# Behind four norms, two weight panels meet tile 0's tokens before either meets tile 1's

### Which function is being tuned?

```python
for layer in range(2):
    mix = attention_layer(h)          # h @ w_in (1024 x 3072), heads, @ w_out (1024 x 1024)
    h = layer_norm(ALPHA * h + mix, ln1_g, ln1_b)
    h = layer_norm(ALPHA * h + jnp.square(jax.nn.relu(h @ w_up)) @ w_down, ln2_g, ln2_b)   # 1024 -> 4096 -> 1024
xn = rms_norm(h, l0_attn_norm)
proj = xn @ w_in_nsa                  # 1024 x 2560, and a narrow part for gates
...                                   # attention of three kinds, gathered experts, a second layer, a last norm
```

### What does the change do?

In the four turns behind a norm, panel 0 and then panel 1 are multiplied with tile 0's tokens, and then both with tile 1's (`project_pair`, `up_pair`); tile 1 is transposed inside panel 1's first pass, at k = 6, and the dummy matmuls of these turns are gone. ScalarE converts panel 1 earlier, behind the root of tile 1's variance. Of panel 1's low part GpSimd makes the first two quarters (`lower_second`) and VectorE the last two, after tile 1 is normalised. In the MLP the first hidden block is transposed inside the second panel's pass over tile 1, and the last down panel is multiplied with k outside and the two column halves inside. The loops of in1's projection and the first MLP round are written out. The diff, without the three new semaphores:

```diff
--- before.py
+++ after.py
@@ -306,6 +306,8 @@
 NEXT = [SCHEDULE[n + 1][1] if SCHEDULE[n + 1][0] == "dense" else f"mlp{SCHEDULE[n + 1][1]}" for n in TURNS]
 NORMED = [{"norm": SCHEDULE[n - 1][1], "heads": "heads"}.get(SCHEDULE[n - 1][0]) for n in TURNS]
 SKEWED = [norm is not None and norm[1] == ["ln"] for norm in NORMED]
+PAIRED = [norm not in (None, "heads") for norm in NORMED]
+POOLED = 2
 
 
 MEETS = [step in ("setup", "attend") for step, arg in SCHEDULE]
@@ -735,6 +740,41 @@
             def tokens(k, t):
                 return [a[:, k, t * P:(t + 1) * P] for a in (xT, xT_lo)]
 
+            def second_ready(first, k):
+                if k % (KT // CHUNKS) == 0:
+                    c = k * CHUNKS // KT
+                    if c < POOLED:
+                        pe.wait_ge(lo_by_pool, POOLED * sum(PAIRED[:turns]) + c + 1)
+                    else:
+                        pe.wait_ge(lo_ready, CHUNKS * (first + 1) + c + 1)
+
+            def project_pair(first, done):
+                parts = [(ring_hi[:, (first + u) % 2, :], ring_lo[:, (first + u) % 2, :]) for u in range(2)]
+                for u in range(2):
+                    pe.wait_ge(proj_read, 2 * (done + u) + 2)
+                    if u == 1:
+                        pe.wait_ge(down_read, 2 * TILES * sum(NORMED[m][0] == "mlp" for m in range(turns + 1) if PAIRED[m]) - 1)
+                    for k in range(KT):
+                        if u == 0:
+                            turned(0, k)
+                            if k % (KT // CHUNKS) == 0:
+                                pe.wait_ge(lo_ready, CHUNKS * first + k * CHUNKS // KT + 1)
+                        else:
+                            second_ready(first, k)
+                            if k == 6:
+                                transposed(turns, 1)
+                        last = three(ps[:, 2 * u, :], tokens(k, 0), [a[:, k * NC:(k + 1) * NC] for a in parts[u]],
+                                     k == 0, k == KT - 1)
+                    last.then_inc(proj_ready, 1)
+                for u in range(2):
+                    for k in range(KT):
+                        if u == 0:
+                            turned(1, k)
+                        last = three(ps[:, 2 * u + 1, :], tokens(k, 1), [a[:, k * NC:(k + 1) * NC] for a in parts[u]],
+                                     k == 0, k == KT - 1)
+                        if k % 4 == 3:
+                            last.then_inc(panel_used, 1)
+
             def project(first, split, count, done, begin=None):
 
                 def one(i2, u, leads=False, begin=None):
@@ -765,6 +805,11 @@
                                 begin.turn_qk(0, 1)
 
 
+                if PAIRED[turns]:
+                    project_pair(first, done)
+                    for u in range(2, count):
+                        one(0, u, begin=begin if u == count - 1 else None)
+                    return
                 one(0, 0, True)
                 if first == FIRST["in0"]:
                     pe.wait_ge(consts_landed, 16 * 4)
@@ -930,9 +975,34 @@
                         if k % 2 == 1:
                             last.then_inc(panel_used, 1)
 
-                up(0, leads=True)
-                turn_hidden(0)
-                up(1)
+                def up_pair():
+                    for rel in range(2):
+                        for k in range(KT):
+                            if rel == 0:
+                                turned(0, k)
+                                if k % (KT // CHUNKS) == 0:
+                                    split_step(0, 0, k * CHUNKS // KT)
+                            else:
+                                second_ready(first, k)
+                                if k == 6:
+                                    transposed(turns, 1)
+                            last = three(ps[:, 4 + rel, :], tokens(k, 0), [a[:, k * NC:(k + 1) * NC] for a in parts_of(rel)],
+                                         k == 0, k == KT - 1)
+                        last.then_inc(up_done, 1)
+                    for rel in range(2):
+                        for k in range(KT):
+                            if rel == 0:
+                                turned(1, k)
+                            elif k == 0:
+                                pe.wait_ge(lead_read, layer + 1)
+                            elif k == 4:
+                                turn_hidden(0)
+                            last = three(ps[:, 3 + rel, :], tokens(k, 1), [a[:, k * NC:(k + 1) * NC] for a in parts_of(rel)],
+                                         k == 0, k == KT - 1)
+                            if k % 4 == 3:
+                                last.then_inc(panel_used, 1)
+
+                up_pair()
                 down(0, 2, start=True)
                 with pe.Fori(1, MLP_CH - 2) as j:
                     turn_hidden(j)
@@ -961,13 +1031,16 @@
                         last = block(2 * MLP_CH - 2, hT[0], k, 1, n)
                     if k % 2 == 1:
                         last.then_inc(panel_used, 1)
-                for n in range(2):
-                    if n == 1 and SKEWED[turns + 1]:
+                for k in range(4):
+                    if k == 2 and SKEWED[turns + 1]:
                         transposed(turns + 1, 0)
-                    for k in range(4):
+                    for n in range(2):
                         last = block(2 * MLP_CH - 1, hT[1], k, 1, n, stop=k == 3)
-                    last.then_inc(down_done, 1)
-                pe.drain().then_inc(panel_used, 2)
+                        if k == 3:
+                            last.then_inc(down_done, 1)
+                    if k == 1:
+                        last.then_inc(panel_used, 1)
+                pe.drain().then_inc(panel_used, 1)
 
             def bank(key):
 
@@ -1338,8 +1411,10 @@
                 upper(first, 0, steps=range(early, CHUNKS))
                 if TURNED[call] == "o":
                     upper(first, 1)
-                if norm not in (None, "heads"):
-                    for _ in norm[1]:
+                if PAIRED[call]:
+                    norm_root(1, 1)
+                    upper(first, 1)
+                    if norm[1] == ["ln", "rms"]:
                         norm_root(1, 1)
                 copies(1)
                 if NEXT[call] == "nsa":
@@ -1351,13 +1426,15 @@
                     last.then_inc(xt_all_ready, 1)
 
             def evict_proj(first, count, done, begin=None):
-                def one(i, u, more=True):
+                def one(i, u, more=True, converted=False):
                     for t in range(TILES):
 
                         if t == 0:
                             apart(act, (proj_ready, i * 2 + (done + u + 1)))
                         else:
-                            if more:
+                            if converted:
+                                pass
+                            elif more:
                                 upper(first, u + 1, i * 2)
                             elif begin is not None:
                                 begin.evict_qk(0, 0)
@@ -1368,13 +1445,13 @@
                              ps[:, 2 * u + t, :]).then_inc(proj_read, 1)
 
                 pairs = (count - 1) // 2
-                if pairs > 1:
+                if pairs > 1 and not PAIRED[turns - 1]:
                     with act.Fori(0, pairs) as i:
                         for u in range(2):
                             one(i, u)
                 else:
                     for n in range(2 * pairs):
-                        one(n // 2, n % 2)
+                        one(n // 2, n % 2, converted=n == 0 and PAIRED[turns - 1])
                 for n in range(2 * pairs, count):
                     one(n // 2, n % 2, more=n + 1 < count)
 
@@ -1424,13 +1501,15 @@
             def mlp(layer):
                 base, first = MLP_CH * layer, FIRST[f"mlp{layer}"]
 
-                def relu(t, j, rel):
+                def relu(t, j, rel, at=None):
 
                     if t == 0:
                         act.wait_ge(up_done, j + (base + 1))
                     else:
                         act.wait_ge(panel_used, rel * 2 + (2 * (first + 1)))
-                    f(hb[:, t, :], ps[:, 4 + t, :], ACT.Relu)
+                    last = f(hb[:, t, :], ps[:, 4 + t if at is None else at, :], ACT.Relu)
+                    if at == 4 and t == 0:
+                        last.then_inc(lead_read, 1)
 
                 def square():
                     act.drain()
@@ -1441,11 +1520,16 @@
                     copy(to[:, 0], ps[:, 6:8, :].rearrange("p a (b c) -> p (a b) c", b=2))\
                         .then_inc(hidt_hi, 1)
 
-                relu(0, 0, 0)
-                upper(first, 1)
-                relu(1, 0, 0)
+                relu(0, 0, 0, at=4)
+                relu(1, 0, 0, at=3)
                 square()
-                with act.Fori(0, MLP_CH - 2) as j:
+                evict_hidden(0, hT[0])
+                relu(0, 1, 1, at=5)
+                upper(first, 2)
```

(30 more changed lines are left out.)

### Where does the old version spend its time?

How to read it: one execution, slowest core, us unless ns; L and a number is a source line. 1 busy time by engine, 2 the same in 40 slices (tenths; PEclk the granted TensorE clock), 3 DMA queues, 4 the chain that set the end, 5 groups by cost and what they waited for, 6 DMA issues and landing times.

```text
span 2332.6 us, 24219 instructions
## 1 busy us (share of the span) xinstructions
PE 2076.8 (89%) x7378; PEld 1198.3 (51%) x7378; DVE 1424.1 (61%) x2980; ACT 871.6 (37%) x2116; POOL 1017.5 (44%) x1104
## 2 busy tenths in 40 slices
PE   7989999999999987898978998886999998878776
PEld 6768877778868643453423443342445444222222
DVE  3674464554477579774576654476846558684445
ACT  3544444645434332652223252223325223222222
POOL 0200000100000047677467566556755756777774
PEclk9999999999999899999999999998999999999999
DMA  8435545155545679999999999999999999999997
GB/s 315 171 124 174 190 161 205 50 190 180 180 145 185 271 319 409 344 396 412 414 410 409 416 411 412 411 414 396 401 415 387 413 413 409 410 409 409 409 410 310
DMA packets 172558, 752.66 MB, mean 323 GB/s; under 512 B 19184, under 2 KB 19472, under 8 KB 152864
## 3 DMA queue, kind: packets, MB, share of 16 engines
q0 software_dynamic: 148640, 544.05, 58.9%
q1 hardware_dynamic: 22224, 198.37, 22.7%
q10 hardware_dynamic: 1584, 8.91, 1.0%
HBM read 750.18 MB, written 4.22 MB: 323 GB/s over the span
## 4 chain that ended last, share of the span: by engine, by line
PE 49%; DMA 19%; DVE 12%; POOL 9%; issue 8%; ACT 2%; DVEq 1%; POOLq 0%; ACTq 0%; SPq 0%
PE ps L998 13%; DMA Z<-v,experts 10%; PE ps L731 8%; PE ps L733 8%; PE ps L732 8%; DMA Z<-u,experts 7%; PE ps L1018 6%; DVE Z L2039 5%; POOL Z L2413 4%; POOL Z L2428 3%; POOL ring L2428 1%; DMA ring<-panels 1%; PE ps L1075 1%; DVE ring_lo L1850 1%; DMA ring<-v,experts 1%
## 5 line engine op out<-in xcount | busy, mean ns | idle before, releaser
L998 PE MATMUL ps<-Z 128*128 128x512 f32 x1792 | 853.7, 622 | 157.8 <-DMA Z<-v,experts 95.4
L2039 DVE CUSTOM_DVE_ANT_0 Z<-Z,ps 128x1024 f32<-128x1024 f32 x512 | 612.0, 1219 | 408.6 <-DMA Z<-u,experts 402.1
L998 PEld LDWEIGHTS ps<-Z 128*128 128x128 f32 x1792 | 335.8, 197 | 635.4 <-issue 393.6
L2413 POOL DMA_INDIRECT Z<-u,experts x512 | 489.7, 956 | 293.0 <-issue 138.1
L2428 POOL DMA_INDIRECT Z<-v,experts x448 | 430.8, 962 | 252.0 <-PE ps L998 145.9
L1850 DVE TENSOR_TENSOR ring_lo<-ring,ring_hi 128x1024 fp32r<-128x1024 f32 x212 | 247.9, 1221 | 195.8 <-ACT ring_hi L1311 195.5
L1470 ACT ACTIVATE hdot<-hdot 128x4 f32<-128x4 f32 x128 | 26.3, 205 | 655.5 <-DVE hdot L2039 655.3
L731 PE MATMUL ps<-ring_hi,xT_lo 128*128 128x512 f32 x592 | 237.9, 402 | 14.2 <-DVE xT_lo L1909 8.9
L1018 PE MATMUL ps<-ring,o 128*128 128x512 f32 x528 | 232.3, 593 | 1.4 <-ACT o L1498 1.4
L732 PE MATMUL ps<-ring_lo,xT 128*128 128x512 f32 x592 | 232.9, 393 | 0.0
L733 PE MATMUL ps<-ring_hi,xT 128*128 128x512 f32 x592 | 232.7, 393 | 0.0
(11 more groups left out here) (285 smaller groups left out, 2152.0 us busy)
## 6 DMA issues: line engine op xcount, KB each, us to landing
ring<-panels SPq DMA_DIRECT2D x106, 1024.0 KB, 5.0
ring<-panels SPq DMA_DIRECT2D x37, 2048.0 KB, 10.4
Z<-u,experts POOLq DMA_INDIRECT x512, 12.1
Z<-v,experts POOLq DMA_INDIRECT x448, 12.8
Z<-panels SPq DMA_DIRECT2D x3, 2048.0 KB, 21.8
gain<-gains ACTq DMA_DIRECT2D x4, 1024.0 KB, 4.7
bias_lines<-bias_line POOLq DMA_DIRECT2D x1, 3072.0 KB, 13.8
gain<-gains ACTq DMA_DIRECT2D x5, 512.0 KB, 6.8
```

What stands on the lines that cost most here:

```text
L998: last = mm(ps[:, c, :], diag[s], vrow[s][:, c * NC:(c + 1) * NC], start=slot == 0, stop=slot == SLOTS - 1 or n == SUMMED[-1] - 1)
L2039: v.tensor_tensor_reduce(out=row, in0=row, in1=dotted, scale=1.0, scalar=0.0, op0=ALU.mult, op1=ALU.add, accum_out=hdot[:, t, slot:slot + 1])\
L2413: g.indirect_dma_start(out=urow[s], out_offset=None, in_=(u0, u1)[layer], in_offset=bass.IndirectOffsetOnAxis(ap=experts[:, t, slot:slot + ...
```

### How long did it take before?

| | |
|---|---|
| time, median of 3 runs | 2331.86 us (2328.55 to 2335.62) |
| the profiled execution | 2334.23 us, span 2332.6 us |
| PE busy | 2076.8 us, 89% of the span |
| DVE (VectorE) busy | 1424.1 us, 61% |
| ACT (ScalarE) busy | 871.6 us, 37% |
| POOL (GpSimd) busy | 1017.5 us, 44% |

### What was expected?

TensorE was taken to set the pace where the change acts, waiting for VectorE. Gains of 4.8 us (mlp0, mlp1), less 1.3 (in1), plus 2 (nsa) made 5.5 us, giving 2326.4 us; predicted 2326.5 us, range 2319 to 2335.

### Faster or slower?

The kernel now needs 0.55% more time.

The changed kernel takes 2344.41 us (median of 6 runs, 2342.27 to 2348.83) against 2331.23 us before (6 runs, 2328.55 to 2337.14): a ratio of 1.0055, 95% interval 1.0044 to 1.0065. It is 13 us slower; 5 us faster was forecast, and the range ended at 2335.

What follows compares the result with a forecast made beforehand.

Steps and rivals of the forecast that it cites:

- a delay of TensorE: In mlp0 and mlp1, TensorE stalls about 1.2 us for panel 1's low part, at some 2 us per quarter panel.
- the way to the other side: GpSimd slower or slowing VectorE, 2 us more per norm; late residual 2.8 us; lower clock before nsa; about 2336 us; slower 0.12.
- mlp0 (forecast -2.4): Ahead of and in mlp0: 3.7 us gap less 1 transposes, plus 1.8, less 1.2 stalls, less 0.9: 2.4 us gained.
- in1's turn without its start (-1.5): At in1, 1.5 us gained the same way as in the MLPs, before charging the later residual.
- mlp1 (-2.4): At mlp1, the same gain as at mlp0, 2.4 us; together 4.8 us.
- nsa (-2): Ahead of nsa, TensorE gets some 2.8 us of useful work in while waiting for VectorE; about 2 us gained.
- The late residual ahead of in1: At the MLP's end, VectorE's residual starts twelve matmuls later, 2.8 us, moving all that follows; net loss 1.3 us.

### Why was the prediction wrong?

**The main cause.** GpSimd's subtractions stop VectorE in the norm that TensorE waits for. In each of the four turns, where a norm stands ahead of a projection, two of VectorE's instructions with two inputs in SBUF take some 2.1 and 2.3 us in place of 0.16 us, because GpSimd's two subtractions of 128x1024 words run then: 4.0 us per turn, 16 us in all. The new order gains some 2 us per turn, and a later residual ahead of in1 costs 2.9 us; what is left of the three is a loss of 10.7 us up to the end of nsa's projection in the traces, and of 13 us in the medians. With zeros written by GpSimd in place of the subtractions, and nothing else altered, the kernel took 2326.09 us in place of 2344.41; with two useless subtractions added to the kernel before at the same moments, that kernel rose from 2331.29 to 2351.55 us; with fills of zeros that kept GpSimd busy for 3.73 us there, it stayed at 2332.82 us.

VectorE's reciprocal, with one input, was not held: it took 0.15 us at 161.70 us, while the first subtraction ran. The two multiplications went from 0.16 us to 2.09 and 2.25 us beside the subtractions, and the second ended with the second subtraction (at 166.35 and 166.34 us). GpSimd's memset, whose record names no input, held nothing: beside it both stayed at 0.16 us.

**The step that failed.** The prediction took the mean of a smaller GpSimd operation (612 ns for 128x256), scaled it to 2 us for a quarter panel (the shortest in the trace took 2.37 us), and charged that only as a delay of TensorE, 1.2 us in a turn. What the subtraction costs VectorE was put at nothing in the sum, without a reason; it stood only in the way to the other side, at 2 us per norm, and that way's 2336 us lay outside the range given. Measured, it is 4 us per norm, and the third and fourth quarters, which VectorE makes behind the norm, move with it. That turned a gain of some 2 us per turn into a loss of some 2 us, in each of the four.

The price could be read in the trace of the kernel before. Far behind the four turns, at 760.82 us, a multiplication of VectorE with 128x4 words takes 0.61 us beside a copy of GpSimd that takes 0.62 us, and 0.16 us everywhere else in that stage. Its record shows no wait.

**What held.** The totals of the other terms came out close to the sum. With the subtractions replaced by zeros, the stretches between the square roots of the norms changed by -2.5 us for mlp0 (forecast -2.4), -2.0 for in1's turn without its start (-1.5), -2.4 for mlp1 (-2.4) and -2.1 for nsa (-2). The late residual ahead of in1 cost 2.9 us (2.8 forecast): the MLP's end now finishes both halves of tile 1 together, so VectorE starts twelve matmuls later. That kernel's 2326.09 us is near the forecast 2326.5 us, so the forecast described the change without its contention. That it meets it so closely is in part luck: the sum charged 1.2 us of waits for GpSimd in a turn, which this kernel does not have, and in their place TensorE waits 0.69 us for VectorE's third quarter ahead of mlp0. The residual's 2.9 us are in the changed kernel too; with the old order put back there the trace gave them back, while the time went only to 2343.42 us, within the spread.

**The clock.** The prediction's way to the other side had a lower clock after the wait ahead of nsa, and that was right in kind: in the changed kernel TensorE waited 6.12 us there and ran at a granted clock of 0.52 from 701 to 707 us. But the kernel before has 0.73 in its wait there (684 to 690 us), and the kernel with zeros also waits, 5.09 us, and has 0.64 from 684 to 690 us, and it is the fastest of the three; this is not the main cause.

### What carries over to other kernels?

Before work goes to an idle engine, ask which instructions of the others run at that moment and whether they hold each other up. Here each GpSimd subtraction of 128x1024 words from SBUF held a two-input instruction of VectorE for about 2 us (3.40 in place of 1.28 us), even one of a single word per partition (2.07 to 2.27 in place of 0.16 us). Put such work beside VectorE's waits, or beside instructions that were not held here, such as the reciprocal with its one input (0.15 us beside a subtraction) or those that take one of two tensors from PSUM (0.86 us for four, beside a copy as alone), and not beside a norm on the critical chain. And when a chain grows, look for small operations with large times: the blocked multiplications here were booked as busy for 2.1 to 2.3 us, not as waiting. The trace of the kernel before is the place to look first: one small operation that takes far longer beside GpSimd than alone gives the price ahead of the change.

### What did the runs show of the hardware that was not expected?

- A VectorE multiplication of 128x1 words took up to 2.27 us in the changed kernel: its record holds the time for which GpSimd keeps it out. The median of the line hides it (19 instructions, 0.16 us); the maximum shows it.
- Which instructions are hit depends on a microsecond of timing, and here the one that started later waited: in the changed kernel VectorE's large instruction started at 160.51 us, ahead of the first subtraction at 160.77, and kept its 1.28 us, while two small multiplications were hit (2.09 and 2.25 us); in the kernel with useless subtractions the first began at 157.65 us, ahead of the large instruction at 158.29, which took 3.40 us, and one small one took 2.07 us. The sum was 4.0 us both times.
- A wait of TensorE cost more than its length with the useless subtractions: behind 3.70 us of waiting ahead of mlp0 its matmuls were 0.43 us apart in place of 0.23, at a granted clock of 0.56 (168 to 172 us); in the changed kernel that turn had its waits in pieces of 1.8 us and less, and the granted clock stayed at 1.00 (158 to 173 us).
